# Input in four column pieces, norm weight applied behind the transposes, and teams of four experts with 32 token slots

## What was changed

At the start, x is loaded in four pieces of 512 columns, the first ahead of the weights and the others behind the first weight load; the raw x is transposed, and the norm weight, now a column per chunk (g_col), is multiplied in as ScalarE and VectorE split the transposed x. The sums of squares move in between the units. The rows of w_in are assigned to chunks as (c p) and no longer (p c). In the expert stage pairs with 64 slots become teams of four experts with 32 slots; a team has 48 chunks, taken four at a time. The same selection, silu and scatter code runs per team, so 8 times and not 16.

```diff
-SLOTS = 64
-PAIRS = EXPERTS // 2
+SLOTS = 32
+TEAM = P // SLOTS
+TEAMS = EXPERTS // TEAM
+X_PARTS = 4
+X_COLS = D // X_PARTS
 RING = 12
-PAIR_CHUNKS = 24
+UP_CHUNKS, DOWN_CHUNKS = 8 * TEAM, 4 * TEAM
+TEAM_CHUNKS = UP_CHUNKS + DOWN_CHUNKS
...
-        w_in_v = w_in.rearrange("l (p c) n -> (l p) c n", c=C)
+        w_in_v = w_in.rearrange("l (c p) n -> p (l c) n", p=P)
...
         @block.sync
-            sp.dma_start(xs[:, 0, :], x_v[0]).then_inc(x_in[0], 16)
-            sp.dma_start(xs[:, 1, :], x_v[1]).then_inc(x_in[1], 16)
+            def load_x(i):
+                cols = slice(i * X_COLS, (i + 1) * X_COLS)
+                sp.dma_start(xs[:, :, cols], x_t[:, :, cols]).then_inc(x_in[i], 16)
+
+            load_x(0)
+            sp.dma_start(ident, consts[:, IDENT:IDENT + P]).then_inc(ident_in, 16)
+            sp.dma_start(g_rows[:, :], norm1_g.rearrange("l (c p) -> (l c) p", p=P)).then_inc(g1_in, 16)
             for q in range(UNITS // 2):
+                if q == 1:
+                    for i in range(1, X_PARTS):
+                        load_x(i)
...
         @block.gpsimd
-            pool.dma_start(g_row, norm1_g.partition_broadcast(P).rearrange("p l n -> p (l n)")).then_inc(g1_in, 16)
-            pool.dma_start(const[:, :], consts).then_inc(const_in, 16)
             pool.wait_ge(z_turned, 8)
...
+            pool.dma_start(const[:, P:CONSTS], consts[:, P:CONSTS]).then_inc(const_in, 16)
...
         @block.scalar
-            for th in range(TH):
-                act.wait_ge(x_in[th], 16)
+            nc.scalar.activation(st[:, RSTD:RSTD + 1], st[:, EPS_AT:EPS_AT + 1], ACT.Sqrt).then_inc(warmed, 1)
+            act.wait_ge(g_turned, 1)
+            nc.scalar.copy(g_col[:, :], ps[:, 7, 0:C]).then_inc(g_ready, 1)
+            act.wait_ge(g_ready, 1)
+
+            def round_z(k):
+                act.wait_ge(z_turned, k + 1)
+                for c in (2 * k, 2 * k + 1):
+                    nc.scalar.activation(zT_hi[:, c * 256:(c + 1) * 256], ps[:, k, c % 2 * 256:(c % 2 + 1) * 256],
+                                         ACT.Copy, scale=g_col[:, c:c + 1]).then_inc(zT_hi_done, 1)
+
+            def square_x(th):
                 nc.scalar.activation(buf_b[:, th * D:(th + 1) * D], xs[:, th, :], ACT.Square,
                                      accum_out=st[:, SSQ + th:SSQ + th + 1]).then_inc(ssq_done, 1)
-            act.wait_ge(ssq_done, TH)
-            norm_root(st[:, RSTD:RSTD + TH], st[:, SSQ:SSQ + TH], D, root_done)
-            for k in range(8):
-                act.wait_ge(z_turned, k + 1)
-                nc.scalar.copy(zT_hi[:, k * 512:(k + 1) * 512], ps[:, k, :]).then_inc(zT_hi_done, 1)
...
             for u in range(UNITS):
+                if u < 8:
+                    round_z(u)
                 round_unit(u)
+                if u in (5, 6):
+                    for i in range(X_PARTS):
+                        act.wait_ge(x_in[i], 16)
+                    square_x(u - 5)
+                if u == 7:
+                    act.wait_ge(ssq_done, TH)
+                    act.wait_ge(warmed, 1)
+                    norm_root(st[:, RSTD:RSTD + TH], st[:, SSQ:SSQ + TH], D, root_done)
+                if u == 11:
+                    act.wait_ge(rstd_ready, 1)
...
         @block.vector
-            v.wait_ge(g1_in, 16)
-            for th in range(TH):
-                v.wait_ge(x_in[th], 16)
-                gained(g_row, th, 0, P)
...
+            def rest_z(k):
+                v.wait_ge(zT_hi_done, 2 * k + 2)
+                for c in (2 * k, 2 * k + 1):
+                    V.scalar_tensor_tensor(zT_lo[:, c * 256:(c + 1) * 256], ps[:, k, c % 2 * 256:(c % 2 + 1) * 256],
+                                           g_col[:, c:c + 1], zT_hi[:, c * 256:(c + 1) * 256].bitcast(F32),
+                                           ALU.mult, ALU.subtract).then_inc(zT_lo_done, 1)
...
             for u in range(UNITS):
+                if u < 8:
+                    rest_z(u)
                 rest_unit(u)
...
         @block.tensor
-            pe.wait_ge(const_in, 16)
-            pe.wait_ge(z_done, TH)
-            turn_z()
+            def turn_x(k):
+
+                pe.wait_ge(x_in[k // 2], 16)
+                if k == 7:
+                    pe.wait_ge(g_ready, 1)
+                for cc in range(2):
+                    for th in range(TH):
+                        c = 2 * k + cc
+                        last = nc.tensor.transpose(ps[:, k, (2 * cc + th) * P:(2 * cc + th + 1) * P],
+                                                   xs[:, th, c * P:(c + 1) * P], ident)
+                last.then_inc(z_turned, 1)
+
+            pe.wait_ge(ident_in, 16)
+            pe.wait_ge(g1_in, 16)
+            nc.tensor.transpose(ps[:, 7, 0:C], g_rows[:, :], const[0:C, IDENT:IDENT + C]).then_inc(g_turned, 1)
+            for k in range(8):
+                turn_x(k)
...
-            def pair(it, more=True):
+            def team(it, more=True):
                 pe.wait_ge(h_e_ready, it * 4 + 4)
                 for q in range(4):
-                    w = [landed_now(it, 4 * q + m) for m in range(4)]
-                    for cc in range(4):
-                        c = 4 * q + cc
-                        for m in range(4):
-                            half = slice(SLOTS * (m % 2), SLOTS * (m % 2 + 1))
-                            last = mm(ps[half, m // 2, :], h_e[:, c, half], w[m][:, cc * NB:(cc + 1) * NB],
-                                      start=(c == 0), stop=(c == C - 1))
-                    last.then_inc(ring_used, 4)
+                    for up in range(2):
+                        w = [landed_now(it, (2 * q + up) * TEAM + m) for m in range(TEAM)]
+                        for cc in range(4):
+                            c = 4 * q + cc
+                            for m in range(TEAM):
+                                part = slice(SLOTS * m, SLOTS * (m + 1))
+                                last = mm(ps[part, up, :], h_e[:, c, part], w[m][:, cc * NB:(cc + 1) * NB],
+                                          start=(c == 0), stop=(c == C - 1))
+                        last.then_inc(ring_used, TEAM)
                     if q == 1:
                         scatter(it)
...
                 for j in range(J):
-                    w = [landed_now(it, 16 + 2 * j + m) for m in range(2)]
+                    w = [landed_now(it, UP_CHUNKS + TEAM * j + m) for m in range(TEAM)]
                     for n in range(4):
-                        for m in range(2):
-                            half = slice(SLOTS * m, SLOTS * (m + 1))
-                            last = mm(ps[half, 4 + n, :], hm_T[:, j, half], w[m][:, n * NB:(n + 1) * NB],
+                        for m in range(TEAM):
+                            part = slice(SLOTS * m, SLOTS * (m + 1))
+                            last = mm(ps[part, 4 + n, :], hm_T[:, j, part], w[m][:, n * NB:(n + 1) * NB],
                                       start=(j == 0), stop=(j == J - 1))
-                    last.then_inc(ring_used, 2)
+                    last.then_inc(ring_used, TEAM)
```

More of the change, by code:

```diff
@@ L119, in build @@
         gr_col = sb("gr_col", [P, HEADS])
+        g_rows = sb("g_rows", [C, P])
+        g_col = sb("g_col", [P, C])
         ps = ctx.enter_context(nc.psum_tensor("ps", [P, 8, 512], F32))
@@ L130, in build @@
         zT = buf_b[:, :].rearrange("p (c t) -> p c t", c=C)
-        g_row = flat[:, 0:D]
         g2_row = flat[:, RV:RV + D]
@@ L181, in build @@
         y_sb = flat[:, 2048:4096]
-        pick_p = flat[:, 6800:7056].rearrange("p (t e s) -> p t e s", t=TH, e=2)
-        gate_p = flat[:, 7056:7312].rearrange("p (t e s) -> p t e s", t=TH, e=2)
+        pick_p = flat[:, 6800:7056].rearrange("p (t e s) -> p t e s", t=TH, e=TEAM)
+        gate_p = flat[:, 7056:7312].rearrange("p (t e s) -> p t e s", t=TH, e=TEAM)
         gate_T = flat[:, 7312:7568]
@@ L187, in build @@
         hm_T = flat[:, 8592:9104].rearrange("p (j s) -> p j s", j=J)
-        x_v = x.rearrange("b (t p) d -> (b t) p d", p=P)
         out_v = out.rearrange("b (t p) d -> (b t) p d", p=P)
-        w_in_v = w_in.rearrange("l (p c) n -> (l p) c n", c=C)
+        x_t = x.rearrange("b (t p) d -> p (b t) d", p=P)
+        w_in_v = w_in.rearrange("l (c p) n -> p (l c) n", p=P)
         w_out_v = w_out.rearrange("l (c p) n -> p (l c) n", p=P)
@@ L198, in build @@
         landed = [sem(f"landed{i}") for i in range(RING)]
-        x_in = [sem("x_in0"), sem("x_in1")]
-        const_in, g1_in, gains_in = sem("const_in"), sem("g1_in"), sem("gains_in")
+        x_in = [sem(f"x_in{i}") for i in range(X_PARTS)]
+        ident_in, const_in, g1_in, gains_in = sem("ident_in"), sem("const_in"), sem("g1_in"), sem("gains_in")
+        g_turned, g_ready = sem("g_turned"), sem("g_ready")
         ret_gain_in, g2_in, router_in = sem("ret_gain_in"), sem("g2_in"), sem("router_in")
@@ L209, in build @@
         zT_by_act, zT_by_dve = sem("zT_by_act"), sem("zT_by_dve")
```

(135 more changed lines are left out.)

## The program it belongs to

```python
def rms_norm(x, g):
    return x * lax.rsqrt(jnp.mean(x * x, -1, keepdims=True) + EPS) * g

proj = rms_norm(x, norm1_g) @ w_in                     # (256, 2048) @ (2048, 6736)
mixed = concat([dsa_attention(...), silu(rg) * norm(retention(...))]) @ w_out
x = x + mixed
h = rms_norm(x, norm2_g)
# router: top-1 of 4 groups, then top-2 of its 8 experts; comb holds the gates, zero elsewhere
a = einsum('nd,edf->nef', h, w1)                       # 32 experts, f = 512
b = einsum('nd,edf->nef', h, w3)
y = einsum('nef,efd->nd', silu(a) * b * comb[..., None], w2)
out = x + y
```

## Baseline

| what | before |
|---|---|
| time, median of 3 (range) | 1459.16 us (1456.6 to 1461.06) |
| profiled execution: own time, span | 1458.88 us, 1456.8 us |
| TensorE matmul busy | 1381.3 us (95%) |
| TensorE weight load busy | 777.1 us (53%) |
| VectorE, ScalarE busy | 494.2 us (34%), 324.6 us (22%) |
| expert matmuls with w1 and w3 (L1348), with w2 (L1382) | 448.6 us, 224.0 us |
| gather (L1311), scatter (L1331) matmuls | 120.5 us, 123.3 us |
| DMA, from about 510 us on | 422 GB/s in nearly every slice |
| chain that ended last | PE 80%, DMA 14%, DVE 3%, ACT 2% |

### Profiler output for the unedited kernel

The page is one execution under the profiler, slowest core; times in us unless marked ns, Lnnn a source line. Parts: engine busy times, 40 slices in busy tenths (PEclk is TensorE's granted clock), DMA queues, the critical chain, the costliest instruction groups (busy, mean ns, idle before and its releaser), DMA issues.

```text
span 1456.8 us, 17365 instructions
## 1 busy us (share of the span) xinstructions
PE 1381.3 (95%) x6665; PEld 777.1 (53%) x6665; DVE 494.2 (34%) x671; ACT 324.6 (22%) x513; POOL 61.0 (4%) x47
## 2 busy tenths in 40 slices
PE   4999999999998799999999999999999999999996
PEld 3888888888887443443434434334344343443432
DVE  5455977544754231131211311213113121131113
ACT  4445554555543010110101101011010010110100
POOL 1000035500100000000000000000000000000000
PEclk9999999999999899999999999999999999999999
DMA  7553544444655599999999999999999999999993
GB/s 271 191 176 132 186 160 142 158 162 148 231 173 214 213 405 422 421 423 422 421 422 422 422 422 422 422 422 422 422 422 422 423 422 422 421 423 422 422 422 161
DMA packets 94965, 482.51 MB, mean 331 GB/s; under 512 B 7609, under 2 KB 36289, under 8 KB 45265
## 3 DMA queue, kind: packets, MB, share of 16 engines
q1 hardware_dynamic: 94176, 478.84, 82.2%
q0 software_dynamic: 752, 3.18, 0.7%
HBM read 479.89 MB, written 2.10 MB: 331 GB/s over the span
## 4 chain that ended last, share of the span: by engine, by line
PE 80%; DMA 14%; DVE 3%; ACT 2%; issue 1%; SPq 0%; ACTq 0%; DVEq 0%; POOLq 0%
PE ps L1348 24%; DMA ring<-w_dram 13%; PE ps L1382 9%; PE ps L1110 9%; PE ps L1112 8%; PE ps L1111 8%; PE ps L1331 8%; PE ps L1311 8%; DVE w_lo L682 1%; ACT flat L630 1%; PE ps L1126 1%; DMA flat<-norm_g_dram 1%; ACT flat L618 1%; PE ps L1398 1%; DVE buf_a L665 0%
## 5 line engine op out<-in xcount | busy, mean ns | idle before, releaser
L1348 PE MATMUL ps<-ring,flat 128*64 128x512 f32 x2048 | 448.6, 593 | 23.0 <-DMA ring<-w_dram 22.0
L1348 PEld LDWEIGHTS ps<-ring,flat 128*64 128x64 f32 x2048 | 150.9, 137 | 315.5 <-issue 315.5
L1043 DVE TENSOR_TENSOR xs<-xs,ps 128x512 f32<-128x512 f32 x136 | 93.4, 687 | 486.9 <-PE ps L1331 465.0
L682 DVE TENSOR_TENSOR w_lo<-ring,w_hi 128x964 fp32r<-128x964 f32 (+2 forms) x144 | 180.7, 1276 | 148.1 <-ACT w_hi L428 147.5
L1110 PE MATMUL ps<-w_hi,zT_hi 128*128 128x482 f32 (+2 forms) x576 | 224.7, 390 | 5.3 <-DVE w_lo L682 5.3
L1382 PE MATMUL ps<-ring,flat 128*64 128x512 f32 x1024 | 224.0, 595 | 1.0 <-ACT flat L630 0.2
L1111 PE MATMUL ps<-w_lo,zT_hi 128*128 128x482 f32 (+2 forms) x576 | 222.1, 386 | 0.0
L1112 PE MATMUL ps<-w_hi,zT_lo 128*128 128x482 f32 (+2 forms) x576 | 222.0, 385 | 0.0
L428 ACT CAST w_hi<-ring 128x964 fp32r<-128x964 f32 (+2 forms) x144 | 142.8, 1015 | 116.4 <-PE ps L1112 116.2
L1382 PEld LDWEIGHTS ps<-ring,flat 128*64 128x64 f32 x1024 | 72.1, 137 | 142.8 <-issue 137.8
L626 ACT ACTIVATE flat<-ps 128x512 f32<-128x512 f32 x16 | 9.6, 597 | 558.8 <-PE ps L1348 558.8
(11 more groups left out here) (183 smaller groups left out, 518.5 us busy)
## 6 DMA issues: line engine op xcount, KB each, us to landing
ring<-w_dram SPq DMA_DIRECT2D x384, 1024.0 KB, 15.1
ring<-w_in_dram SPq DMA_DIRECT2D x52, 964.0 KB, 4.8
ring<-w_out_dram SPq DMA_DIRECT2D x16, 1024.0 KB, 5.0
ring<-w_in_dram SPq DMA_DIRECT2D x4, 940.0 KB, 4.8
xs<-x_dram SPq DMA_DIRECT2D x2, 1024.0 KB, 7.0
flat<-norm_g_dram POOLq DMA_DIRECT2D x2, 1024.0 KB, 8.2
out_dram<-xs SPq DMA_DIRECT2D x4, 512.0 KB, 2.6
const<-consts_dram POOLq DMA_DIRECT2D x1, 576.0 KB, 10.9
```

The source lines that it names most:

```text
L682: V.tensor_tensor(split(w_lo, u), raw(u), split(w_hi, u).bitcast(F32), ALU.subtract).then_inc(lo_done, 1)
L1043: V.tensor_tensor(xo, xo, ps[:, 3 - s % 2, :], ALU.add).then_inc(added, 1)
L1348: last = mm(ps[half, m // 2, :], h_e[:, c, half], w[m][:, cc * NB:(cc + 1) * NB], start=(c == 0), stop=(c == C - 1))
```

## Measured

New time over old: 0.9839, so faster.

The kernel takes 1436.17 us (median of 4 executions, 1432.71 to 1436.96) where it took 1459.13 us. The ratio is 0.9839 with a 95% interval of 0.9817 to 0.9862: faster by 23.0 us, or 1.6%. The prediction said 1430 us, with 1416 to 1446 as its range. The profiled execution of after (span 1430.6 us) is the shortest of its four, whose spans go up to 1434.8 us; so differences between the two profiles come out about 3 us larger than between the medians.

The account below looks back on a forecast made before the run. TensorE was taken to bind up to about 465 us, full DMA engines the expert stage. Gains of 15 us (start) and 16 us (expert stream) off 1459 give 1428; 2 us added for the clock: 1430 us, range 1416 to 1446.

Parts of the forecast that it names:

- when the last of x lands: Start: all four x pieces land near 10.5 us, after about 3.1 MB in the queue.
- how much faster the loading itself gets: Expert stream: TensorE stops being slower for the first pairs; the last 372 chunks take 925 us, ending near 1424 us, not 1430.
- what stands behind the last chunk: End: about 26 us before; after, one 3.5 us group and 13.6 us of copies, scatter and store.
- The expert stage is set by loading: Expert stage: DMA engines are full at 417 GB/s, so halving TensorE's work there is mostly not time.
- The start gains 15 us: Start: first projection matmul at 12 to 13 us, where it stood at 27.43 us; gain about 15 us.
- Four experts' products run side by side in half the time per group: Expert stage: with four 32-column products side by side, a group of four chunks takes 3.5 us, where it took 7.09 us.
- The stream starts 3.5 us earlier: Expert stage start: TensorE's first release, at 501 us before, and the saturated stream come 3.5 us earlier.
- TensorE waits six of every ten us: Expert stage: the waiting TensorE may drop to its 1.2 GHz level, lengthening the tail; 2 us added.
- The strongest way to the other side: Expert stage: one expert receives over 32 tokens; seven further passes of about 950 us, some 8,100 us in all; slower 0.06.
- 14 us net for the teams: Expert stage: a gain of 16 us from earlier release, loading and shorter end, with 2 us added back for TensorE's clock.

## Afterwards

### Why the prediction was nearly right, and what it overstated

The kernel went from 1459.1 to 1436.2 us; the forecast was 1430 us (range 1416 to 1446). Direction and place held, and most of the mechanism; the gain was forecast as 29 us and was 23.0 us. Three of its terms were mis-sized: when the last of x lands, how much faster the loading itself gets, and what stands behind the last chunk.

The main cause of the outcome: the kernel has a start and a projection part in which TensorE is nearly always busy, and an expert part in which 403 MB of weights are loaded at 422 GB/s. The change shortens what stands ahead of that load and what stands behind it, and leaves the load alone. The new start alone gave 13.5 us (1445.32 us), the teams alone gave 9.3 us (1449.58 us), and together they gave 23.0 us.

Step by step:

- The expert stage is set by loading, so less TensorE work in it is mostly not time. Right. From the first release of ring slots to the end of loading it took 928.8 us before and 928.1 us after, though TensorE's busy time fell by 317 us. With each gather and scatter product of the teams issued twice, the kernel took 1436.22 us, the same as without.
- The start gains 15 us, with the first projection matmul at 12 to 13 us. Direction right, size a little too large: it stood at 15.96 us, not at 27.43 us (at 14.38 us in the kernel with the new start alone), and the new start alone gave 13.5 us. The step that failed is the landing of x. The forecast had all four pieces there near 10.5 us, after 3.1 MB; in fact the last three landed at about 11.6, 13.0 and 14.4 us, and by 14.3 us the queues had moved 3.9 MB, at a mean of 273 GB/s. What the forecast had behind the last landing was right: 1.6 us to the matmul, forecast as 1.5 to 2.5 us. The transposes of the last three pieces, 24 of 32, ran from 11.59 us in one stretch of 4.6 us, so by these figures the transposes would have held the matmul nearly as long had the last two pieces landed together with the second; that was not tested. With all x ahead of the first weights the transposes began at 9.02 us, but the matmul came at 17.87 us, since the first weights were late.
- Four experts' products run side by side in half the time per group. Right where the clock is full: 32 matmul records, four chunks, took 3.67 us (granted clock 1.00) where 7.09 us had gone. The Trainium skill, TensorEngine Tiling (Array Packing), section on performance considerations, says that a stationary operand of 32 columns allows four column tiles and one of 64 two; the ratio of 1.93 agrees.
- The stream starts 3.5 us earlier. Right: from the first gather to the first release it took 13.7 us and not 17.3 us; in the kernel with teams alone 14.7 us.
- In before, TensorE was the slower side for the first pairs, and this stops, so that the last 372 chunks take 925 us. This failed: they took 928.1 us, only 0.7 us less than the 928.8 us of before. The forecast took every chunk at the full rate. After the change the first 10 us behind the release ran at 355 GB/s and the last two slices of 1 us at 213 and 107 GB/s; against 422 GB/s this loses, as an estimate from these figures, 1.6 and 1.2 us.
- Behind the last chunk one group and 13.6 us remain, 17.1 us in all. Mechanism right, size too small: from the end of loading to the end of the span it took 19.6 us (26.8 us before). The last group took 5.09 us and not 3.5 us, at a granted clock that was 0.50 at first and 1.00 only from 1415 us on, and it began 0.8 us behind the end of loading at 1411 us. That the end had moved from silu to the last chunks was tested: without silu's reciprocal of 3.35 us the pairs gained 3.8 us (1455.16 us), the teams nothing (1436.97 us).
- TensorE waits six of every ten us, its clock drops, and this costs 2 us at the end. The drop came, the share was wrong: the waits were 325 us, about 35% of the stage, since the products took longer at a mean granted clock of 0.82. The cost at the end was about 1.4 us.
- The strongest way to the other side, one expert with more than 32 tokens and seven more passes, some 8,100 us in all: it did not occur. The trace has 1024 matmul records on w2, those of one pass.

Together: the forecast had 15 us for the start, where the new start alone gave 13.5, and 14 us net for the teams, where they alone gave 9.3. Between the profiles of before and after, the teams' part is 11.5 us: 3.6 us ahead of the first release, 0.7 us in loading and 7.2 us behind it. So some 2 to 3 us of the miss lie in the sizes above, nearly all of it the loading that got no faster. The other 2 us or so are the distance between profiles and medians (26.2 us against 23.0 us for the whole change), and in which stage they lie is open.

### What to carry to other kernels

Where a long stage is bound by loading, first price what stands ahead of the first transfer that can flow freely and what stands behind the last one; work taken from an engine between them was worth nothing here, though its busy time fell by 317 us. At the end of such a stage, ask how much work can only begin once the last chunk is there: here the wider last groups shortened it, and they also took the silu off the path. At a start, an early operand helps only if the other operand of the same matmul isn't delayed by it, and several pieces in flight at once should not be priced as if they all landed with the first.

### What the runs showed of the hardware

TensorE's granted clock fell in a load-bound stage once its work was halved: 0.82 as a mean from 540 to 1400 us, against 1.00 before. Groups of 32 matmul records took 3.67 us at the full clock and 5.1 to 6.6 us where the clock was at 1.2 GHz for a part or all of them. This cost nothing while loading was the bound, and about 1.4 us (5.09 less 3.67 us) in the last group.

The clock after a pause also differs between executions of the same code. In the profile of before, the first eight projection matmuls followed each other at about 0.40 us, at a granted clock of 0.50; in the kernel with teams alone, whose start is the same, they did so at about 0.22 us, at a granted clock of 1.00. The Trainium skill, TensorE: Matmul & The Clock Gate, Part 1, says that the count of matmuls run at the low level varies from run to run of one kernel; these two profiles agree. The last 16 of the router's matmuls show such a spread too: 3.19 us in the profile of before (granted clock 0.55), 2.56 us with teams alone (0.72) and 1.92 us in after (1.00). In the kernel with teams alone these two places give about 2 us, and with the 0.7 us by which the first projection matmul stood earlier they explain most of the 3.3 us by which the first gather moved in the kernel with teams alone. They also explain most of why the first gather of after moved by 14.7 us where its first projection matmul moved by 11.5 us, and why a difference of 2 or 3 us between two profiles says little without the medians.

Doubling gather and scatter raised the granted clock of the expert stage from 0.82 to 0.85, with no effect on the time. The doubled work took 101 us more, but TensorE's busy time rose by only 70.5 us, as the expert products took 34 us less than in after.
